# The front of a decoder layer in a new order: halved chunk and token tiles, more filler matmuls, other load times

**Profiler page.** One profiled execution on the slowest core, in us unless ns is written; L12 is line 12 of the kernel. 1 busy time (PEld: TensorE's weight loads), 2 busy tenths in 40 slices (PEclk: granted clock), 3 DMA queues, 4 the chain that ended last, 5 costly groups with the idle time before them and its releaser, 6 DMA issues.

```text
span 317.5 us, 4861 instructions; the slowest of 8 cores (314.6 to 317.5 us)
## 1 busy us (share of the span) xinstructions
PE 304.0 (96%) x1823; PEld 267.6 (84%) x1823; DVE 222.5 (70%) x408; ACT 204.5 (64%) x342; POOL 42.9 (14%) x40
## 2 busy tenths in 40 slices
PE   8689999999999999999999999999999999998992
PEld 6589988889988888887899999889999888786771
DVE  2769971648978877988688837656813556887994
ACT  3669865645554554947683674888644377897752
POOL 2020510000000001000000063330033100446400
PEclk9899999999999999999999999999999999999997
DMA  7838684200212240412413251522306306999901
GB/s 177 286 91 312 219 233 166 66 3 0 86 49 68 66 159 22 132 68 79 148 51 123 73 194 67 200 67 68 117 17 199 132 2 180 279 291 310 309 23 68
DMA packets 16361, 41.26 MB, mean 130 GB/s; under 512 B 1665, under 2 KB 7969, under 8 KB 16210
## 3 DMA queue, kind: packets, MB, share of 16 engines
q1 hardware_dynamic: 14832, 37.03, 36.9%
q0 software_dynamic: 1008, 2.83, 2.9%
q10 hardware_dynamic: 498, 1.09, 1.1%
HBM read 40.42 MB, written 0.52 MB: 129 GB/s over the span
## 4 chain that ended last, share of the span: by engine, by line
PE 82%; DVE 7%; ACT 5%; DMA 2%; issue 2%; SPq 0%; ACTq 0%; DVEq 0%
PE ps L574 20%; PE ps L576 20%; PE ps L575 20%; PE ps L783 6%; PE ps L752 6%; PE ps L740 3%; PE ps L739 3%; DMA raw<-in_w_chunks 2%; PE ps L594 2%; DVE wl L1036 1%; ACT ka L879 1%; DVE kb L1056 1%; PE ps L697 1%; DVE pt L1249 1%; ACT prob L994 0%
## 5 line engine op out<-in xcount | busy, mean ns | idle before, releaser
L574 PE MATMUL ps<-wh,xh 128*128 128x256 f32 (+1 forms) x224 | 71.1, 317 | 3.0 <-DVE xl L1189 2.1
L575 PE MATMUL ps<-wl,xh 128*128 128x256 f32 (+1 forms) x224 | 69.5, 310 | 0.0
L576 PE MATMUL ps<-wh,xl 128*128 128x256 f32 (+1 forms) x224 | 69.5, 310 | 0.0
L848 ACT ACTIVATE wh<-raw 128x1024 fp32r<-128x1024 f32 x48 | 49.8, 1055 | 17.2 <-PE ps L576 13.0
L574 PE MATMUL ps<-xh,wh 128*128 128x512 f32 (+2 forms) x136 | 52.5, 386 | 0.1
L576 PE MATMUL ps<-xh,wl 128*128 128x512 f32 (+2 forms) x136 | 51.4, 378 | 0.0
L575 PE MATMUL ps<-xl,wh 128*128 128x512 f32 (+2 forms) x136 | 51.3, 377 | 0.0
L1036 DVE TENSOR_TENSOR wl<-raw,wh 128x1024 fp32r<-128x1024 f32 x39 | 48.5, 1249 | 3.2 <-ACT wh L848 3.1
L574 PEld LDWEIGHTS ps<-wh,xh 128*128 128x128 f32 x224 | 42.8, 191 | 5.9 <-DVE xl L1189 2.3
L576 PEld LDWEIGHTS ps<-wh,xl 128*128 128x128 f32 x224 | 42.7, 191 | 2.3
L575 PEld LDWEIGHTS ps<-wl,xh 128*128 128x128 f32 x224 | 42.8, 191 | 1.8
(11 more groups left out here) (214 smaller groups left out, 481.4 us busy)
## 6 DMA issues: line engine op xcount, KB each, us to landing
raw<-in_w_chunks SPq DMA_DIRECT2D x50, 512.0 KB, 4.1
xt<-in_x SPq DMA_DIRECT2D x8, 512.0 KB, 6.2
over_h<-in_w_chunks SPq DMA_DIRECT2D x6, 512.0 KB, 6.7
over_l<-in_w_chunks SPq DMA_DIRECT2D x6, 512.0 KB, 7.3
w<-in_w POOLq DMA_DIRECT2D x1, 1024.0 KB, 10.5
table<-in_tab_slc POOLq DMA_DIRECT2D x1, 512.0 KB, 3.8
table<-in_tab_dil ACTq DMA_DIRECT2D x1, 512.0 KB, 4.0
x_own<-in_x POOLq DMA_DIRECT2D x1, 512.0 KB, 4.2
```

Source lines behind the costliest of these rows:

```text
L574: nc.tensor.matmul(dst, lh, rh, start=first, stop=False, skip_group_check=True)
L575: nc.tensor.matmul(dst, lh, rl, start=False, stop=False, skip_group_check=True)
L576: return nc.tensor.matmul(dst, ll, rh, start=False, stop=last, skip_group_check=True)
L848: nc.scalar.activation(high, given, ACT.Copy).then_inc(s_wh, 1)
```

**Starting point.**

- median of 3 runs: 318.56 us
- the profiled execution, its own time: 319.22 us
- its span (slowest of 8 cores, core 1): 317.5 us
- spans of the other cores: 314.6 to 315.8 us
- granted clock of core 1, mean: 0.989
- granted clock of the other cores, mean: 0.994 to 0.999
- PE busy: 304.0 us, 96%
- DVE busy: 222.5 us, 70%
- ACT busy: 204.5 us, 64%
- POOL busy: 42.9 us, 14%

**Task.**

```python
def hybrid_layer(xn, w_in, ...):
    proj = jnp.einsum('bsd,dc->bsc', xn, w_in)          # 1024 tokens x 1024 channels, float32
    q_n, kv_n, g_n, z_n, qkv_d, z_d, mg = jnp.split(proj, offs, axis=-1)
    o_nsa = nsa_attention(...) * jax.nn.silu(z_n)       # compressed, selected and window attention, 8 heads
    o_dil = dilated_attention(...) * jax.nn.silu(z_d)   # three dilated patterns, 8 heads
    mg = jax.nn.sigmoid(mg.reshape(B, S, 2, D_MODEL))
    merged = mg[:, :, 0] * (o_nsa @ w_br_nsa) + mg[:, :, 1] * (o_dil @ w_br_dil)
    return merged @ w_out

def reference(x, norm_g, w_in, ..., final_g):
    h = x
    xn = rmsnorm(h, norm_g[0])
    h = h + hybrid_layer(xn, w_in[0], ...)
    return rmsnorm(h, final_g)
```

**Modification.** The list `ORDER` is changed in its first line. The first weight chunk (chunk 0) is cut in two halves, with semaphores of their own, and the matmuls of the first product wait for each half. The second token tile is scaled, transposed and cut in halves as the first one was; the cut of the second half is a word of its own, `XU`, so that other work can stand between the halves. The gain is copied in two halves. In `ORDER` the copy and the first tile's cut stand ahead of the cut of chunk 0. The fillers are 10 instead of 2 between `GB` and `XT0`, 13 instead of 4 between `XT0` and `VN7:0`, and 8 instead of 1 between `VN7:0` and `XT1`. SyncE issues the load of the first token tile, then waits for a memset of GpSimd that raises `s_pad` (in the profile before it is the 0.31 us memset of v_cmp at 2.02 us), and then issues the others as before. Function `landed` is defined and not called.

```diff
 ORDER = """
-F F F NM0 F F F F GB Wl SQ0 F Wh F GC XT0 F F NM1 SQ1 F Wl F VN7:0 F Wh XT1 VN7:1 SQ2 NM2 NM3 SQ3 E VN3:0 XT2 E VN3:1 SQ4 NM4
+F F F NM0 F F F F GB SQ0 GC F F F F F F F F F F XT0 Wl F Wh XU0 F F F F F F F F F F F F SQ1 NM1 Wl VN7:0 F F F F F F F F Wh XT1 XU1 VN7:1 SQ2 NM2 NM3 SQ3 E VN3:0 XT2 E VN3:1 SQ4 NM4
     XT3 Wh E Wl VN4:0 NM5 SQ5 Wl Wh GW VN4:1 XT4 SQ6 E VN5:0 VN5:1 SQ7 NM6 NM7 XT5 Wl Wh Q0:0 Wl Wh VN6:0 E VN6:1 XT6 XT7 Wl Wh
     Wl Wh Q0:1 E Kslc.0:0 E Kslc.0:1 QE0 Kslc.1:0 E Wh QT0 Kslc.1:1 Wl VT:0 VT:1
 S0 E VTT N0 Ck.0:0 X0 Ck.1:0 VTE
...
 NBANK = 4
+HALVED = 2
...
-                for word in LOADS:
+                def landed(word):
                     n = int(word[1:])
+                    if word[0] == "w":
+                        return s_raw[RAW[n]], 16 * RAW[:n + 1].count(RAW[n])
+                    return s_x[n % 3], 16 * (n // 3 + 1)
+
+                for j, word in enumerate(LOADS):
+                    n = int(word[1:])
+                    if j == 1:
+
+                        sp.wait_ge(s_pad, 1)
                     if word[0] == "w":
                         load_chunk(n)
                         continue
...
                     if n == 0:
                         pe.wait_ge(s_ident, 2)
-                        pe.wait_ge(s_xn_half, 1)
+                    if n < HALVED:
+                        pe.wait_ge(s_xn_half, n + 1)
                     else:
                         pe.wait_ge(s_xn, n + 1)
                     if n == 1:
@@ -588,9 +600,9 @@
                     if n >= 2:
                         pe.wait_ge(s_xl, n - 1)
                     for k in range(KT):
-                        if n == 0 and k == KT // 2:
+                        if n < HALVED and k == KT // 2:
                             last.then_inc(s_turn_half, 1)
-                            pe.wait_ge(s_xn, 1)
+                            pe.wait_ge(s_xn, n + 1)
                         last = nc.tensor.transpose(ps[:, 2 + 2 * (n % 2) + k // 4, (k % 4) * P:(k % 4 + 1) * P],
                                                    xn[n % 2][:, k * P:(k + 1) * P], ident[:, :])
                     last.then_inc(s_turn, 1)
...
                     elif kind == "VN":
                         t = u[1]
-                        if t == OWN and part == 0:
-                            pe.wait_ge(s_xl_half, 1)
+                        n = TILE_ORDER.index(t)
+                        if n < HALVED and part == 0:
+                            pe.wait_ge(s_xl_half, n + 1)
                         else:
-                            pe.wait_ge(s_xl, TILE_ORDER.index(t) + 1)
+                            pe.wait_ge(s_xl, n + 1)
                         c = unit_chunk(u, part)
                         high, low = high_low(c)
-                        pe.wait_ge(*low_cut(c))
+                        if c == 0 and t == OWN:
+                            pe.wait_ge(s_wl_half, 1)
+                        else:
+                            pe.wait_ge(*low_cut(c))
                         rows = slice(t * P, (t + 1) * P)
                         for k in range(part * KT // 2, (part + 1) * KT // 2):
+                            if c == 0 and t == OWN and k == 2:
+                                pe.wait_ge(*low_cut(c))
                             cols = slice(k % 4 * 2 * P, (k % 4 + 1) * 2 * P)
                             last = three(ps[:, b, 0:2 * P], xh[:, k, rows], xl[:, k, rows], high[:, cols], low[:, cols], k == 0, k == KT - 1)
...
                     given, high, _ = cut_operands(c)
+                    if c == 0:
+                        nc.scalar.activation(high[:, 0:2, :], given[:, 0:2, :], ACT.Copy).then_inc(s_wh_half, 1)
+                        nc.scalar.activation(high[:, 2:4, :], given[:, 2:4, :], ACT.Copy).then_inc(s_wh, 1)
+                        return
                     nc.scalar.activation(high, given, ACT.Copy).then_inc(s_wh, 1)
...
                     elif step[0] == "GC":
 
+                        act.wait_ge(s_xn_half, 1)
+                        nc.scalar.activation(norm_gb[:, 0:HALF], ps[:, 4, :], ACT.Copy)
                         act.wait_ge(s_xn, 1)
-                        nc.scalar.activation(norm_gb[:, :], ps[:, 4:6, :].rearrange("p b c -> p (b c)"), ACT.Copy).then_inc(s_const, 1)
+                        nc.scalar.activation(norm_gb[:, HALF:D], ps[:, 5, :], ACT.Copy).then_inc(s_const, 1)
                     elif step[0] == "XT":
                         n = step[1]
                         t, bank = TILE_ORDER[n], 2 + 2 * (n % 2)
-                        if n == 0:
-                            act.wait_ge(s_turn_half, 1)
-                            nc.scalar.activation(xh[:, 0:4, t * P:(t + 1) * P], ps[:, 2, :].rearrange("p (k t) -> p k t", t=P), ACT.Copy).then_inc(s_xh_half, 1)
-                            act.wait_ge(s_turn, 1)
-                            nc.scalar.activation(xh[:, 4:8, t * P:(t + 1) * P], ps[:, 3, :].rearrange("p (k t) -> p k t", t=P), ACT.Copy).then_inc(s_xh, 1)
+                        if n < HALVED:
+                            act.wait_ge(s_turn_half, n + 1)
+                            nc.scalar.activation(xh[:, 0:4, t * P:(t + 1) * P], ps[:, bank, :].rearrange("p (k t) -> p k t", t=P), ACT.Copy).then_inc(s_xh_half, 1)
                             continue
                         act.wait_ge(s_turn, n + 1)
                         nc.scalar.activation(xh[:, :, t * P:(t + 1) * P], ps[:, bank:bank + 2, :].rearrange("p b (k t) -> p (b k) t", t=P),
                                              ACT.Copy).then_inc(s_xh, 1)
+                    elif step[0] == "XU":
+                        n = step[1]
+                        t, bank = TILE_ORDER[n], 3 + 2 * (n % 2)
+                        act.wait_ge(s_turn, n + 1)
+                        nc.scalar.activation(xh[:, 4:8, t * P:(t + 1) * P], ps[:, bank, :].rearrange("p (k t) -> p k t", t=P), ACT.Copy).then_inc(s_xh, 1)
...
             def _(dve):
                 def cut_low(c):
+                    given, high, low = cut_operands(c)
+                    if c == 0:
+                        dve.wait_ge(s_wh_half, 1)
+                        nc.vector.tensor_tensor(low[:, 0:2, :], given[:, 0:2, :], high[:, 0:2, :].bitcast(f32), ALU.subtract).then_inc(s_wl_half, 1)
+                        dve.wait_ge(s_wh, 1)
+                        nc.vector.tensor_tensor(low[:, 2:4, :], given[:, 2:4, :], high[:, 2:4, :].bitcast(f32), ALU.subtract).then_inc(s_wl, 1)
+                        return
                     dve.wait_ge(s_wh, c + 1)
-                    given, high, low = cut_operands(c)
                     nc.vector.tensor_tensor(low, given, high.bitcast(f32), ALU.subtract).then_inc(s_wl, 1)
...
                         dve.wait_ge(s_turn, n - 1)
+                    if n < HALVED:
+                        for b, done in ((0, s_xn_half), (1, s_xn)):
+                            cols = slice(b * HALF, (b + 1) * HALF)
+                            nc.vector.scalar_tensor_tensor(xn[n % 2][:, cols], xt[n % 3][:, cols], stat[:, 2, n:n + 1], norm_gb[:, cols],
+                                                           ALU.mult, ALU.mult).then_inc(done, 1)
+                        return
                     nc.vector.scalar_tensor_tensor(xn[n % 2][:, :], xt[n % 3][:, :], stat[:, 2, n:n + 1], norm_gb[:, :],
                                                    ALU.mult, ALU.mult).then_inc(s_xn, 1)
...
-                                                        xh[:, k:k + 4, t * P:(t + 1) * P].bitcast(f32), ALU.subtract).then_inc(low, 1)
+                        if n < HALVED:
+                            dve.wait_ge(s_xh_half, n + 1)
+                            nc.vector.tensor_tensor(xl[:, 0:4, t * P:(t + 1) * P], ps[:, bank, :].rearrange("p (k t) -> p k t", t=P),
+                                                    xh[:, 0:4, t * P:(t + 1) * P].bitcast(f32), ALU.subtract).then_inc(s_xl_half, 1)
                             continue
```

More of the change, by code:

```diff
@@ L389, in program @@
         s_wh, s_wl, s_used, s_unit, s_eh = (sem(n) for n in ("s_wh", "s_wl", "s_used", "s_unit", "s_eh"))
+        s_wh_half, s_wl_half = sem("s_wh_half"), sem("s_wl_half")
         s_free = [sem(f"s_free{b}") for b in range(NBANK)]
@@ L1194, in _ @@
                                                 xh[:, :, t * P:(t + 1) * P].bitcast(f32), ALU.subtract).then_inc(s_xl, 1)
+                    elif step[0] == "XU":
+                        n = step[1]
+                        t, bank = TILE_ORDER[n], 3 + 2 * (n % 2)
+                        dve.wait_ge(s_xh, n + 1)
+                        nc.vector.tensor_tensor(xl[:, 4:8, t * P:(t + 1) * P], ps[:, bank, :].rearrange("p (k t) -> p k t", t=P),
+                                                xh[:, 4:8, t * P:(t + 1) * P].bitcast(f32), ALU.subtract).then_inc(s_xl, 1)
                     elif step[0] == "GW":
```

**Outcome.** About level: a run takes 0.44% more time than it did.

The changed kernel took 319.69 us (median of 6 runs, 319.50 to 320.08) where the kernel before took 318.44 us (median of 6, 317.88 to 319.16). The ratio is 1.0044 with a 95% interval of 1.0024 to 1.0064: slower by 0.4%, 1.25 us. The profiled execution took 319.77 us.

What follows compares the result with a forecast made beforehand. The prediction took TensorE's queue order and the first two tiles' needs as the bound. Fillers, transposes and half product summed to third-tile transposes at 22.8 against 20.88 us, 1.9 us later: 320.5 us, range 319.2 to 321.8 us.

Steps and rivals of the forecast that it cites:

- The fillers can't be skipped: TensorE's queue before the second tile's transposes: added fillers must run however early loads and halves are ready.
- One filler matmul, two records, costs 0.265 us: Fillers on TensorE: eight records took 1.06 us, so one filler costs 0.265 us and 24 add 6.4 us.
- transposes and the half product: TensorE's queue at full clock: eight transposes take 1.06 us, a half product at most 1.6 us.
- The sum: TensorE's queue at full clock, from fillers at 7.28 us to second tile's transposes ending at 19.2, third tile's at 22.8 us.
- From there to the third tile's transposes: Second to third tile's transposes, by ScalarE and VectorE: 4.0 us after the former end, less some 0.4 us by halving.
- The base of the difference: Third tile's transposes in the old kernel taken at 20.88 us, against 22.8 us changed: 1.9 us later.
- A shift of the third tile's transposes reaches the end: Behind the third tile's transposes matmuls hardly stop, TensorE busy 4.00 of 4.00 us, so a shift arrives almost whole.
- The gaps and the low clock give back less than the fillers cost: First two tiles on TensorE: fillers add 6.4 us; removing the idle 2.08 us and the 0.50 clock returns less.
- The idle 2.08 us ahead of the first product, put down to the queue on ScalarE: Before the first value product at 12.26 us: high cut, gain copy and transposed tile queue on ScalarE; the change removes this idle.
- The halves: Second to third tile's transposes, by way of ScalarE and VectorE: halving saves some 0.4 us of 4.0 us.

**Why the prediction was right, and where its steps missed.**

The forecast was slower, by 1.9 us to 320.5 us, within 319.2 to 321.8 us. Measured were 1.25 us and 319.69 us. That the mechanism is right is shown; that the time came so close is in part luck, as two errors of 2 us nearly cancel (below). The main cause is the one it named: 24 filler matmuls were added to TensorE's queue in the first 16 us, and they last longer than the waits that they replace. With the fillers put back to their old number and all else of the change kept, the kernel took 0.9975 of the time before [0.9959, 0.9991]; with the fillers alone added to the old kernel it took 1.0041 [1.0022, 1.0060], the same as the whole change at 1.0044. The third tile's transposes, behind which TensorE hardly stops, start at 18.4 us without the added fillers and at 20.4 us with them (means of 8 cores).

- **The fillers can't be skipped: right.** From the first filler behind the gain's broadcast to the third tile's transposes it is 13.87 to 13.90 us on each of the eight cores, though the first tile was taken up anywhere from 4.28 to 5.14 us. A wait ends when the data is there; a filler ends when it ends.
- **One filler matmul, two records, costs 0.265 us: mis-sized, it is 0.223.** Eight records took 1.06 us, and I divided. But each record starts 0.111 us after the one before, and only the last one's modelled end (about 0.28 us) sticks out. In the changed kernel 20 records reach from 6.62 to 8.85 us. 31 fillers are 6.9 us and not 8.2; the 24 added ones are 5.35 us and not 6.4. The Trainium skill (Perfetto Trace Analysis, section Tensor Engine Instruction (MATMUL, LD_WEIGHTS)) says that the end of a matmul in the profile is an estimate and not a measurement, and these rows agree: what one matmul costs in a row of them is read from start to start.
- **The same error for transposes and the half product:** eight transposes hold the queue for 0.87 us (8.85 to 9.72) and not 1.06, a half product for 1.52 us (12.54 to 14.06) and not 1.6. The sum also began at 7.28 us, as on core 1 before, where the fillers now began at 6.62. Together this makes the second tile's transposes start at 15.85 us on core 1 where the sum has 18.1.
- **From there to the third tile's transposes: right.** The sum has 4.7 us, the trace 4.66 (15.85 to 20.51).
- **The base of the difference: wrong.** I took 20.88 us as the old start of the third tile's transposes. That was core 1, the slowest, whose clock had fallen to 0.50 behind 2.08 us of idle time. The mean of the eight cores was 18.96 us, and six of them stood exactly 10.97 or 10.98 us behind the cut of chunk 0. On core 1 itself, for which the sum was made, the start came 0.37 us earlier (20.51) and not 1.9 us later. The sum came out 2.4 us too late (22.8 for a mean of 20.39) and the base 1.9 us too late, and the two errors nearly cancel: forecast shift 1.9 us, measured 1.43 us.
- **A shift of the third tile's transposes reaches the end: right.** 296.4 to 297.0 us follow them on every core of both kernels.
- **The gaps and the low clock give back less than the fillers cost: right.** The 24 fillers add 5.35 us to the queue, and the third tile's transposes come 2.0 us later with them than with the old number (20.39 against 18.35 and 18.37 us). The low clock touched few cores: in the profiled execution one of eight, and in 12 of 29 executions of the old kernel some core had a mean granted clock of 0.992 or less, as core 1 had 0.989, and in none of ten on another chip; with the fillers alone added no core had in ten. This is worth something, as the time is that of the slowest core: with the fillers alone the mean span of the eight cores rose by 1.95 us (315.73 to 317.68, means over the executions) and that of the slowest by 1.18 (317.15 to 318.33). With few fillers, the halves and the late loads TensorE was idle for up to 1.6 us ahead of the first product and in the profiled execution its clock read 1.00 on all eight cores up to 26 us; five of 80 cores in its ten executions had a mean of 0.990 or less, and that kernel was faster all the same.
- **The idle 2.08 us ahead of the first product, put down to the queue on ScalarE: half the story.** ScalarE itself stood idle for 2.09 us on core 1, until chunk 0 landed at 9.0 us, and its queue began there. The prediction had no term for that load; the changed kernel cuts chunk 0 later anyway, at 9.98 us, and doesn't wait for it.
- **The halves: too small a term to have carried the outcome, but real.** I gave them 0.4 us. Beside the full set of fillers they are worth 0.37 us; without the added fillers and without the later loads they and the new order take the transposes from 18.96 to 18.35 us, and the time to 0.9981 of the time before [0.9965, 0.9997].
- **The later issue of the other loads:** the prediction left it out, and for the changed kernel that was right: with the wait for the memset taken away, the 13.9 us stayed as they were on six cores, and grew on two whose first tile landed late. In the old kernel that wait alone cost as much as the fillers, 1.0049 [1.0030, 1.0068], since the chain there began with the load of chunk 0, which was cut 1.33 us later, and six cores fell to the low clock. The two costs don't add: each sets another chain, and the longer one is paid.

Open is how few fillers would do: only the two numbers 7 and 31 were tried, and no more than the 0.2% of the halves and the new order is shown as a gain. The traces allow an estimate. With 7 fillers and no load wait the first product starts 3.10 us behind the first transposes and the second tile's transposes 2.45 us behind that, on every core within 0.01 us; with 31 fillers these are 3.69 and 3.30 us. At 0.223 us each, two fewer in the first stretch and three fewer in the second would still fill the waits and cost under 0.2 us in each.

**What to carry to other kernels.**

A filler in an in-order queue is a wait of fixed length: it is free only where it is shorter than the shortest wait it stands in, so look first on how many cores, and in how many executions, the clock really falls there. Take the cost of a pipelined instruction from start to start, and the base of a comparison from several cores, since the slowest one may show an accident. Where a chain begins with a load, find the load that leads it (here chunk 0 on ScalarE's queue, 10.97 us ahead of the third tile) before making another one early.

**What the runs showed that was not expected.**

- **The moment at which TensorE gets fast varies by core and execution.** In the changed kernel the first 14 filler records are 0.225 us apart on core 3 (1.13 to 4.28); later ones are 0.111 us apart. On most cores the step from the one spacing to the other falls within the gain's broadcast, whose four records took from 1.88 to 3.24 us, although the granted clock reads 1.00 from the start. On core 7, then on core 3, there with the window from 2 to 4 us (its PEclk is the third number from the end):

```profile
4.14 1.88 PE L814 MATMUL ps<-table,mix_nsa 128*128 128x512 f32 x4
...
19.76 1.09 PE L606 MATMUL ps<-ident,xn 128*128 128x128 f32 x8 [0.76 <-DVE xn L1205]
```

```profile
1.13 3.36 PE L809 MATMUL ps<-mix_nsa 128*128 128x128 f32 x14 [1.13 <-DVE mix_nsa L1208]
4.28 3.24 PE L814 MATMUL ps<-table,mix_nsa 128*128 128x512 f32 x4
...
21.24 1.09 PE L606 MATMUL ps<-ident,xn 128*128 128x128 f32 x8 [0.75 <-DVE xn L1205]
```

```profile
2.00:4.00 2.00, 2.00 (x11) 2.00 (x11) 0.27 (x1) 1.49 (x2) 0.45 (x2) 1.00 0.81 238
```

  The Trainium skill (TensorE: Matmul & The Clock Gate, section What's actually happening) says that the array is throttled by default, that activity releases it, and that the moment varies from run to run. The spacings here, 0.225 us at first and 0.111 us later, agree. Where TensorE's queue is fixed, as in the changed kernel, the 1.5 us between these two cores go straight into the third tile's start; in the old kernel six cores of eight hang on the landing of chunk 0 instead.
- **The low clock is not a matter of the idle time's length alone.** In the old kernel core 1 was idle for 2.08 us, took up matmuls at 12.26 us at full clock and fell in the window from 13 to 14 us (0.84; 0.50 behind it); with the load wait alone cores 2 and 7 kept full clock through 2.26 us, and core 5, idle for 3.83 us, fell and needed 2.73 us for the first half product (12.87 to 15.60) instead of about 1.5.
- **A load alone on the queue lands little earlier.** The first tile was taken up at 4.69 to 4.81 us in the mean of the cores in the three kernels that hold the other loads back, and at 4.94 to 5.27 us in the four that don't. In the old kernel with nothing but the wait added, the cut of the chunk behind it began 1.33 us later for 0.13 us gained.
